# Projection in two passes over kept token tiles, with the matrix memory's gate rows computed inside the second pass

### Which function is being tuned?

```
hx = modulate(rms_norm(x, norm1_g), sh1, sc1)      # 1024 latent tokens
hc = modulate(rms_norm(ctx, norm1_g), csh1, csc1)  # 256 context tokens
px, pc = split_cols(hx @ w_in), split_cols(hc @ w_in)
# columns of w_in (2224): cq 384, ckv 256, k_rope 32 | mq 256, mk 256, mv 512 | o 512 | gates 16
# mLSTM, chunks of 128 tokens, both directions, 4 heads:
log_i, log_f = gates_i, log_sigmoid(gates_f)
b      = cumsum(log_f)                    # within a chunk
m_t    = max(b + m, max_s(b_t - b_s + log_i_s))
w_inter, w_src, decay = exp(b + m - m_t), exp(b_last - b + log_i - m_new), exp(b_last + m - m_new)
C_new  = decay * C + sum_s w_src[s] v[s] k[s]^T
h      = (intra-chunk part + w_inter * C q) / max(|den|, exp(-m_t))
```

### Which lines change?

The token tiles and the first part of w_in (mq, mk, mv and gates, 1040 columns) are loaded in the modulation phase, whose queue now waits for three small loads only. The projection goes over the ten tiles twice. The first pass normalises, transposes and keeps all ten tiles on chip, and makes mq, mk, mv, the gates and the later modulation. The second pass makes the latents and the output gate from the kept tiles, with the other 1184 columns of w_in, loaded in the first four latent tiles of the first pass. The gates' row work stands between the tiles of the second pass: a slice in each turn of VectorE from the second tile on, gate transposes at tile 3, column transposes at tiles 8 and 9. Its constants and zeroed buffers are made by GpSimd. The loops over tiles are unrolled, and the matrix memory's phase begins with a clearing of used semaphores and a barrier of all engines.

```diff
 # modulation, DMA queue
+for t in range(TC):
+    sp.dma_start((m.x0, m.x1)[t][:, :], csrc[t]).then_inc(m.s_x[t], 16)
 for k in range(KD):
-    sp.dma_start(m.w_in[:, k, :], w_in_src[k]).then_inc(s_ld, 16)
-sp.wait_ge(s_ld, 16 * (KD + 3))
+    sp.dma_start(m.wA[:, k, 0:1024], w_in_src[k][:, C_MQ:C_O]).then_inc(m.s_wA[k], 16)
+sp.dma_start(m.wA[:, :, 1024:1040], a["w_in"].rearrange("l (k p) n -> p (l k) n", p=P)[:, :, C_G:]).then_inc(m.s_wA[KD], 16)
+sp.wait_ge(s_ld, 16 * 3)
 # projection, DMA queue, for each latent tile t (u = t - TC)
 sp.wait_ge(s_xn, t - 1)
 sp.dma_start(xt[j][:, :], xsrc[u]).then_inc(m.s_x[j], 16)
 sp.wait_ge(s_mu, u)
 sp.dma_start(wm[:, :, :], wm_src[...]).then_inc(s_wm, 16)
+if u < KD // 2:
+    for k in range(2 * u, 2 * u + 2):
+        sp.dma_start(m.wB[:, k, 0:C_MQ], w_in_src[k][:, 0:C_MQ]).then_inc(s_wB, 16)
+        sp.dma_start(m.wB[:, k, C_MQ:], w_in_src[k][:, C_O:C_G]).then_inc(s_wB, 16)
 # projection, TensorE
-def tile(t, j, kind):        # one pass
-    group(j, 0, C_Q, C_KV, s_g0); group(j, 1, C_KV, C_MQ, s_g1)
-    ... # later modulation, mq
-    group(j, 2, C_MK, C_MK + 512, s_g2)
-    x_transposes(t + 1, 1 - j, after(kind))
-    group(j, 3, C_MK + 512, C_MK + 1024, s_g3); group(j, 4, C_MK + 1024, IN_W, s_g4)
-    ... # transposes of the latents
+for t in range(NT):          # first pass
+    ... # mq, later modulation
+    group(t, m.wA, 2, 256, 768, s_kv, first=(t == 0))
+    x_transposes(t + 1)
+    group(t, m.wA, 3, 768, 1040, s_vg)
+pe.wait_ge(s_wB, 32 * KD)
+for t in range(NT):          # second pass
+    if u >= 0:
+        pe.wait_ge(s_ctn, t)
+        group(t, m.wB, 0, C_Q, C_KV, s_q)
+    elif t:
+        pe.wait_ge(s_ctn, t)
+    group(t, m.wB, 1, C_KV, C_MQ, s_lat)
+    if t == 3:
+        gate_transposes()
+    elif t == 8:
+        column_transposes(0, (ra, rwi))
+    if u >= 0:
+        group(t, m.wB, 2, C_MQ, C_MQ + 512, s_o)
+    pe.wait_ge(s_ctn, t + 1)
+    ... # transposes of the latents
+    if t == 9:
+        column_transposes(1, (rem, rws))
 # projection, VectorE, second pass, after the latents of tile t are normed
+if t == 1: gate_parts()
+elif t == 2: log_gates()
+elif t == 3: gate_rows(); sums(0, NT // 2)
+elif t == 4: sums(NT // 2, NT); gd.done(dve.tensor_tensor(ra[:, :], ri[:, :], rb[:, :], ALU.subtract))
+elif t == 5: maxima(0, NT // 2)
+elif t == 6: maxima(NT // 2, NT)
+elif t == 7: exponents()
+...
+if t == 8: columns(0)
+elif t == 9: columns(1)
 # matrix memory
+nc.clear_and_free_semaphores(RELEASED)
+nc.all_engine_barrier()
+RELEASED.clear()
-... # the same gate work, ahead of the first products
```

More of the change, by code:

```diff
@@ L105, in phase_modulation @@
         w_in_src = a["w_in"].rearrange("l (k p) n -> (l k) p n", p=P)
+        csrc = a["ctx"].rearrange("b (t p) d -> (b t) p d", p=P)
+        m.s_x = [sem("xtile_in0"), sem("xtile_in1")]
+        m.s_wA = [sem(f"mixer_weights_in{k}") for k in range(KD + 1)]
+        (m.x0, m.x1), _ = m.run(m.R1 + 32768 + 4 * KEYS + 8192, [("x0", [P, D], F32), ("x1", [P, D], F32)])
         with nc.Block() as block:
@@ L203, in phase_projection @@
         s_ms = [sem("later_mod_stored0"), sem("later_mod_stored1")]
[L205 to L213, removed]
+        s_wB = sem("latent_weights_in")
+        s_q, s_lat, s_o = sem("cq_done"), sem("ckv_done"), sem("o_gate_done")
+        s_qr, s_kr = sem("cq_rstd_ready"), sem("ckv_rstd_ready")
+        s_ctn, s_cT = sem("latents_normed"), sem("latentsT_in_psum")
+        s_cTa, s_cTd, s_eo = sem("cqT_kept"), sem("ckvT_kept"), sem("o_gate_kept")
@@ new lines, in phase_projection @@
+        s_cst, s_pc, s_gd = sem("mlstm_constants"), sem("mlstm_constant_chain"), sem("gate_chain")
+        s_fa, s_fl, s_pad, s_gT = sem("abs_f_ready"), sem("log1p_ready"), sem("gates_padded"), sem("gatesT_in_psum")
+        s_ex, s_exd = sem("exponents_ready"), sem("exponentials_ready")
+        s_qc, s_qcd, s_dec = sem("columns_in_psum"), sem("columns_kept"), sem("decay_in_psum")
+        o_lat = SB0 + 4608 + 4 * (TX * MH * MV + NT * MH * (MV + 1) + NT * MH * MQK + 2 * SEQ)
+        (wm,), end = m.run(o_lat, [("later_wmod", [P, KD, 512], F32)])
@@ new lines, in phase_projection @@
+        assert end <= m.W
+        (xn, bm), end = m.run(SB0 + 4608, [("xn", [P, D], F32), ("later_bmod", [P, TX, P], F32)])
+        assert end <= SB0 + 4608 + 4 * TX * MH * MV
+        hx = [m.at(f"hx{t}", [P, KD, P], F32, m.R1 + 4096 * t if t < 8 else m.R1 + 32768 + 4 * KEYS + 4096 * (t - 8)) for t in range(NT)]
+        after_hx = m.R1 + 32768 + 4 * KEYS + 8192
+        (junk, st, mraw, mrow0, mrow1), end = m.run(after_hx + 8192, [
+            ("junk", [P, D], BF16), ("stats", [P, 16], F32), ("later_raw", [P, P], F32),
@@ new lines, in phase_projection @@
+        assert end <= m.R1
+        ri, rf, rb = ra, rwi, rem
+        m.rm, m.rwi = rm, rwi
+        (m.sel, kwt0, kwt1, cst0, cst1), end = m.run(m.R1, [
+            ("sel", [ROWS, 8, P], F32), ("kwt0", [P, MH, P], F32), ("kwt1", [P, MH, P], F32),
+            ("cst0", [P, 2, MV + 1], F32), ("cst1", [P, 2, MV + 1], F32)])
+        assert end <= m.R1 + 4 * 4096
+        (qz0, qz1), _ = m.run(m.R1 + 4 * 4096, [("qz0", [P, MH, P], F32), ("qz1", [P, MH, P], F32)])
+        m.kwt, m.cst, m.qz = (kwt0, kwt1), (cst0, cst1), (qz0, qz1)
@@ L217, in phase_projection @@
         wm_src = a["w_mod"].rearrange("l (k p) n -> p (l k) n", p=P)
+        w_in_src = a["w_in"].rearrange("l (k p) n -> (l k) p n", p=P)
         T = PS[:, 6:8, :].rearrange("p b n -> p (b n)")
         xsrc = a["x"].rearrange("b (t p) d -> (b t) p d", p=P)
[L220 to L232, removed]
@@ L234, in after @@
-        def after(kind):
-            return min(kind + 1, 2)
+        DIRS = ((0, 1), (32, -1))
+        ORDER = (list(range(NT)), list(range(TC - 1, -1, -1)) + list(range(NT - 1, TC - 1, -1)))
+        G0 = 3
         with nc.Block() as block:
@@ L240, in _ @@
                 pool.memset(bm[:, :, :], 0.0).then_inc(s_bz, 1)
+                pool.wait_ge(s_vg, NT)
+                pool.memset(gg[:, :, :], 0.0).then_inc(s_cst, 1)
+                pool.memset(rb[:, :], 0.0)
+                pool.memset(mprev[:, :], 0.0)
+                pool.memset(rm[:, :], 0.0).then_inc(s_cst, 1)
+                pool.wait_ge(s_xT, NT)
+                pool.memset(m.selp[:, :, :], 0.0)
+                pool.memset(m.identb[:, :], 0.0)
+                pool.memset(m.maskb[:, :, :], 0.0).then_inc(s_pc, 1)
+                pool.wait_ge(s_pc, 1)
+                v = m.selp[:, :, :].rearrange("r (d c) (e n) -> r d (c e) n", d=2, e=2)
+                for d in range(2):
+                    pool.affine_select(out=v[:, d], in_=v[:, d], compare_op=ALU.not_equal, fill=1.0, base=-32 * d,
+                                       pattern=[[-1, 4], [0, MQK]], channel_multiplier=1)
+                pool.affine_select(out=m.identb[:, :], in_=m.identb[:, :], compare_op=ALU.not_equal, fill=1.0,
+                                   base=0, pattern=[[-1, P]], channel_multiplier=1)
+                for d, step in enumerate((1, -1)):
+                    ins = pool.affine_select(out=m.maskb[:, d, :], in_=m.maskb[:, d, :], compare_op=ALU.is_ge, fill=1e30,
+                                             base=0, pattern=[[step, P]], channel_multiplier=-step)
+                ins.then_inc(s_cst, 1)
+                pool.wait_ge(s_lat, 1)
+                pool.memset(m.sel[:, :, :], 0.0).then_inc(s_pc, 1)
+                pool.wait_ge(s_pc, 2)
+                v = m.sel[:, :, :].rearrange("r (d h) n -> r d h n", d=2)
+                pool.affine_select(out=v, in_=v, compare_op=ALU.not_equal, fill=1.0, base=0,
+                                   pattern=[[-32, 2], [-1, MH], [0, P]], channel_multiplier=1)
+                pool.wait_ge(s_lat, TC)
+                for d in range(2):
+                    pool.memset(m.kwt[d][:, :, :], 0.0)
+                pool.wait_ge(s_o, 2)
+                for d in range(2):
+                    pool.memset(m.cst[d][:, :, :], 0.0)
+                pool.wait_ge(s_o, 3)
+                for d in range(2):
+                    ins = pool.memset(m.qz[d][:, :, :], 0.0)
+                ins.then_inc(s_cst, 1)
             @block.sync
@@ L244, in store @@
                 def store(u, j):
-                    sp.wait_ge(s_mr, u + 2)
-                    sp.dma_start(a["mod"][0:1, bass.ds(u * 512 + M_G1, 512)].rearrange("a (g n) -> (a g) n", g=4),
+                    sp.wait_ge(s_mr, u + 1)
+                    sp.dma_start(a["mod"][0:1, u * 512 + M_G1:u * 512 + M_G1 + 512].rearrange("a (g n) -> (a g) n", g=4),
                                  mrow[j][0:P:32, :]).then_inc(s_ms[j], 16)
-                def tile(t, j, kind):
[L250 to L262, removed]
                 sp.wait_ge(s_bz, 1)
@@ L266, in _ @@
                                  a["b_mod"][:, M_G1:].rearrange("l (u g n) -> l u g n", g=4, n=P)[:, :, g, :]).then_inc(s_bm, 16)
[L267 to L271, removed]
+                for t in range(TC, NT):
```

(243 more changed lines are left out.)

324 lines of the change are left out of this document (101 added, 223 removed).

### Where does the old version spend its time?

How to read it: one execution, slowest core, us unless ns; L and a number is a source line. 1 busy time by engine, 2 the same in 40 slices (tenths; PEclk the granted TensorE clock), 3 DMA queues, 4 the chain that set the end, 5 groups by cost and what they waited for, 6 DMA issues and landing times. The chain is left out here.

```text
span 3027.9 us, 38446 instructions
## 1 busy us (share of the span) xinstructions
PE 2776.0 (92%) x12628; PEld 2027.3 (67%) x12628; DVE 2213.0 (73%) x2320; ACT 1548.2 (51%) x1494; POOL 257.8 (9%) x214
## 2 busy tenths in 40 slices
PE   4999859699999796699999999999999999999993
PEld 2666549355555343588888888878888888888882
DVE  1111266445453686799999999999999999999995
ACT  1222112123333111477777777777777777777774
POOL 0000000000000000011111111111111111111110
PEclk7999969799999897899999999999999999999997
DMA  7122000200000313366438589969766966669993
GB/s 292 63 76 69 29 0 0 75 6 4 6 0 1 115 62 133 127 205 206 157 98 297 194 310 377 378 225 345 233 208 212 378 212 212 212 231 358 377 350 134
DMA packets 254953, 527.31 MB, mean 174 GB/s; under 512 B 26689, under 2 KB 26946, under 8 KB 252770
## 3 DMA queue, kind: packets, MB, share of 16 engines
q1 hardware_dynamic: 238112, 475.58, 43.4%
q0 software_dynamic: 13968, 50.86, 7.1%
q10 hardware_dynamic: 2834, 0.36, 0.1%
HBM read 487.92 MB, written 38.81 MB: 174 GB/s over the span
## 5 line engine op out<-in xcount | busy, mean ns | idle before, releaser
L1875 DVE TENSOR_TENSOR wl<-w,wh 128x2048 fp32r<-128x2048 f32 x580 | 1301.1, 2283 | 27.1 <-ACT wh L1823 21.2
L1823 ACT ACTIVATE wh<-w 128x2048 fp32r<-128x2048 f32 x580 | 1111.0, 1916 | 291.2 <-PE PS L1737 291.2
L1737 PE MATMUL PS<-wh,xTh 128*128 128x512 f32 x1536 | 497.7, 405 | 4.0 <-DVE wl L1875 4.0
L1737 PE MATMUL PS<-wl,xTh 128*128 128x512 f32 x1536 | 475.2, 391 | 0.0
L1737 PE MATMUL PS<-wh,xTl 128*128 128x512 f32 x1536 | 474.5, 390 | 0.0
L1737 PEld LDWEIGHTS PS<-wh,xTh 128*128 128x128 f32 x1536 | 286.0, 189 | 68.1 <-DVE wl L1875 4.9
L1737 PEld LDWEIGHTS PS<-wl,xTh 128*128 128x128 f32 x1536 | 288.7, 188 | 61.6
L1737 PEld LDWEIGHTS PS<-wh,xTl 128*128 128x128 f32 x1536 | 288.7, 188 | 61.5
L1737 PE MATMUL PS<-wh,hTh 128*128 128x512 f32 x768 | 261.7, 422 | 0.0
L436 PE MATMUL PS<-w_in,hx 128*128 128x512 f32 (+5 forms) x768 | 249.6, 483 | 1.6 <-ACT hx L298 1.6
L1737 PE MATMUL PS<-wh,hTl 128*128 128x512 f32 x768 | 241.2, 395 | 0.0
(11 more groups left out here) (333 smaller groups left out, 2821.4 us busy)
## 6 DMA issues: line engine op xcount, KB each, us to landing
w<-in_w_gu_dram SPq DMA_DIRECT2D x512, 512.0 KB, 9.3
w<-in_w_down_dram SPq DMA_DIRECT2D x256, 512.0 KB, 9.5
later_wmod<-in_w_mod_dram SPq DMA_DIRECT2D x8, 2048.0 KB, 8.0
w_in<-in_w_in_dram SPq DMA_DIRECT2D x8, 1112.0 KB, 30.7
wmod<-in_w_mod_dram SPq DMA_DIRECT2D x8, 1024.0 KB, 13.5
x<-in_x_dram SPq DMA_DIRECT2D x8, 512.0 KB, 3.3
w_out<-in_w_out_dram SPq DMA_DIRECT2D x1, 4096.0 KB, 13.0
ox<-in_x_dram SPq DMA_DIRECT2D x8, 512.0 KB, 3.7
```

Of the source, the lines that this page charges most:

```text
L1737: mm = pe.matmul(PS[:, bank + g, :], op[:, k, :], ws[slot][:, kk, g, :], start=False, stop=(last and op is xs[1]))
L1823: act.activation(wh[c % SLOTS][:, :], w[c][:, :], ACT.Copy).then_inc(s_hi, 1)
L1875: dve.tensor_tensor(wl[c % SLOTS][:, :], w[c % NW][:, :], wh[c % SLOTS][:, :].bitcast(F32), ALU.subtract).then_inc(s_lo, 1)
```

### How long did it take before?

| | before |
|---|---|
| median of 3 runs (lowest to highest) | 3035.42 us (3030.49 to 3035.45) |
| the profiled execution's own time | 3029.76 us |
| its span in the profile | 3027.9 us |
| mean granted clock of TensorE | 0.951 |
| TensorE busy, share of the span | 2776.0 us, 92% |
| VectorE busy | 2213.0 us, 73% |
| projection products on TensorE, first to last | 58.0 to 362.4 us |
| start to start of two latent tiles in the projection | 94.07 to 127.70 us, 33.6 us |

### Faster or slower?

Change in run time: -1.8%.

| | before | after |
|---|---|---|
| median (lowest to highest), 4 runs each | 3035.15 us (3030.49 to 3035.45) | 2979.22 us (2976.73 to 2981.03) |
| ratio, 95% interval | | 0.9819 (0.9802 to 0.9836) |
| the profiled execution's own time | 3029.76 us | 2979.89 us |
| its span | 3027.9 us | 2978.1 us |
| mean granted clock of TensorE | 0.951 | 0.958 |

A forecast was written before the change was run, and what follows sets the result against it. TensorE's idle time before attention was taken as the bound: 19 + 55.6 - 19, about 55 us, plus another 3 us from the clock, gave 2977 us, range 2965 to 2992 us.

The forecast's parts named there:

- the one that was named: Between projection and matrix memory: 55.6 us of gate work with TensorE idle goes, its slices fitting under second-pass latent tiles.
- The start: Before the projection: with four of nine megabytes of w_in needed, first product at about 39 us, not 58.0; gives 19 us.
- What the hidden gate work gives back: Projection and its end: transposes with copies 11 us, phase boundary with barrier 3 us, two context tiles 5 us come back.
- The clock: First chunks of the matrix memory: shorter idle time lets them escape some of the low clock, another 3 us.
- The rival: First pass: queued loads cost each of eight latent tiles 8 us, 64 us lost, about 3042 us; chance of slower 0.03.

### Why the prediction came out near the time while three of its terms missed

The forecast was 2977 us, the measured time 2979.2 us against 3035.2 us before. The main cause is the one that was named: TensorE no longer stands idle for the matrix memory's gates. With the gate work put back in one piece behind the second pass, and everything else of the change kept, the kernel took 3025.6 us, 46.4 us more than with the slices. The rest belongs to the earlier start: with all of w_in loaded ahead again, and the slices kept, the first projection product came 12.8 us later and the kernel took 2999.7 us, 20.4 us more; its profiled execution took 12.1 us more than the changed kernel's. These two sum to more than the whole 55.9 us. Taken the other way round, each part beside the kernel before, the slices are worth 34.4 us and the rest 9.3 us. The traces agree better: the first state product is 42.4 us later without the slices and 13.9 us later without the earlier start, 56.3 us together, and 55.3 us later in the kernel before.

**The start.** The forecast gave it 19 us, from a first product at 39 us once the weights no longer end the block. It brought 10.1 us, 58.0 to 47.9 us. The step that failed is that the weights of the first pass and the first normalised tile, and nothing else, would set the start. The modulation's block still waited for three small loads, and the last of them, a table of 160 KB, landed at 40.1 us, issued at 4.2 us. With these waits moved ahead of the second pass, where the loads are first used, the first product came at 38.4 us and the kernel took 2971.1 us, 8.1 us less. So the 19 us of the forecast fit the start of a kernel without that wait (58.0 to 38.4 us). The Trainium skill, "DMA: Bandwidth & Descriptors", section "Issuing engines are not separate DMA queues", says that transfers run on the same 16 engines and interleave, whichever engine issued them. The trace agrees: the table, on ScalarE's own queue, landed only after 35.9 us, beside the 14 MB that the other queue moved up to then. In the kernel before it took 27.2 us.

**What the hidden gate work gives back.** Of the 55.6 us between the projection's last transpose and the first state product the forecast took 19 us back: 11 us for transposes and copies, 3 us for the phase boundary, 5 us for the two context tiles. It was 10.4 us: the projection grew by 5.3 us, 304.4 to 309.7 us from its first product to its last latent transpose, and 5.1 us stand between that and the first state product. TensorE's waits at the two context tiles cost 4.5 us and the wait at the boundary 2.8 us, about as forecast. The transposes were mis-sized. In the kernel before they took some 10.5 us at half clock (twenty gate transposes 4.3 us, forty column transposes and the decay products 6.1 us). Inside the second pass they ran at full clock, and ten gate transposes did for both kinds of gates: these added 1.1 us to TensorE's time, twenty column transposes 1.4 us, and the other twenty with the decay products at the end 2.3 us, 4.8 us in all instead of 11 us. The three parts make 12.1 us against the 10.4 us seen; which row the 1.7 us between them belong to stays open. So the forecast's 19 us was 8.6 us too large, and nearly made up for the start's 9 us.

**The clock.** The forecast gained 3 us from a higher clock at the first chunks. Instead 3.9 us were lost between the first state product and attention. The clock was back 28.1 us after the first state product, where before it had been back after 18.4 us. An estimate from these rows: 9.7 us more at half the clock cost about 4.9 us, and the first group of products, now still at full clock, gained 0.75 us (1.31 against 2.06 us). The step that failed is that less idle time ahead would spare the first chunks. TensorE waited 2.8 us, ran a group of eight products, waited 1.1 us, and the granted clock went from 1.00 (2.4 GHz, until 362.7 us) to 0.50 (1.2 GHz, from 365 us). With unused transposes put into the waits between the first groups the clock still fell for a moment (0.50 in 367.0 to 369.2 us), but the mean of 365 to 378 us was 0.87, and attention began 5.9 us earlier; the whole time, 2977.2 us, fell by 2.0 us, less than the spread of its runs.

**What held.** Both passes have the matmul columns of before, a latent tile of the first pass takes 17.1 us without a wait, and the 2 MB modulation loads land in 8.0 us. The rival, in which these loads queue up and cost 8 us a tile, did not happen: the timeline shows no wait of TensorE between the first product and the second pass.

By the traces the sum is 10.1 + 45.2 - 3.9 = 51.4 us up to the start of attention, where the forecast had 19 + 36.6 + 3 = 58.6 us. The medians differ by 55.9 us; the profiled execution of the kernel before was 5.4 us faster than its median, and why executions differ by that much no run shows. That the forecast came within 2.2 us of the measured time is luck: two terms missed by about 9 us in opposite directions, and of the 7 us by which the clock's term missed 4.5 us do not show, as the medians differ by that much more than the traces. The cause, the hidden gate work, was forecast rightly, and so was most of its size.

### What carries over to other kernels?

A serial chain of small vector work between two phases of the matmul engine is worth most of its length (here 45.2 of 55.6 us) if it can be cut into slices that fit under the matmuls of the phase before; ask what input it needs and whether the phase can make that input first. When the large load at a barrier is taken away, list every other thing the barrier waits for, with the time at which each lands: the next one sets the new end, and a small table beside bulk traffic can be that one. Price moved work at the clock of the place it moves to.

### What did the runs show of the hardware that was not expected?

- A 160 KB table of 128-byte rows, issued at 4.2 us on a queue of its own, took 27.2 us to land beside the transfers of the kernel before and 35.9 us beside those of the changed kernel. The changed kernel moved fewer bytes up to then, not more, in another order (two token tiles ahead of the weights) and in weight rows of 4 KB instead of 8.9 KB; which of the two it was no run separates. With the rest of w_in loaded behind the first-pass weights as well it took 36.0 us, so the bytes queued later did not matter.
- After a stretch in which TensorE waited at most 2.8 us at a time, its granted clock went from 1.0 to 0.50 and stayed there for 26 us, 13 of them with TensorE busy without a break (378 to 391 us, granted 0.51). Two waits of 2.3 us around the context tiles of the second pass stand beside a granted clock of 1.00 (208 to 222 us) in the changed kernel's profiled execution, and of 0.80 in that of the kernel with the small loads' waits moved.
- With unused transposes in the waits it was back by about 369 us, and the group of eight products there took 1.08 us instead of 2.09 us.
